# Top-k of the expert routing in three rounds of 4, 4 and 8 units instead of four of 2, 2, 4 and 8

## The edit

The table of rounds has three entries in place of four. All positions follow from it: the rounds start at blocks 0, 28 and 56 in place of 0, 16, 32 and 60, and the last ends at block 108 in place of 112. The number of blocks before the last transposes (`FREE`, 114) stays, as do the units and the order in which they come.

```diff
-ROUND_HEADS = (2, 2, 4, 8)
+ROUND_HEADS = (4, 4, 8)
 N_ROUNDS = len(ROUND_HEADS)
 ROUND_UNIT = [sum(ROUND_HEADS[:r]) for r in range(N_ROUNDS)]
 BUILD_BLOCKS, SOFT_BLOCKS = 2, 2
 ROUND_AT = [6 * ROUND_UNIT[r] + (BUILD_BLOCKS + SOFT_BLOCKS) * r for r in range(N_ROUNDS)]
```

## What the kernel has to compute

```python
q = (ht @ w_q).reshape(T, PEER_HEADS, 2, PEER_HALF)
scores = jnp.einsum('thcd,hckd->thck', q, sub_keys).astype(jnp.float32)
s1, i1 = lax.top_k(scores[:, :, 0], PEER_TOPK)
s2, i2 = lax.top_k(scores[:, :, 1], PEER_TOPK)
cand_s = (s1[..., :, None] + s2[..., None, :]).reshape(T, PEER_HEADS, PEER_TOPK * PEER_TOPK)
...
top_s, pos = lax.top_k(cand_s, PEER_TOPK)
idx = jnp.take_along_axis(cand_i, pos, axis=-1)
g = jax.nn.softmax(top_s, axis=-1)
...
act = jax.nn.gelu(jnp.einsum('pd,phkd->phk', hb, ue))
return jnp.einsum('phk,phkd->pd', gb.astype(hb.dtype) * act, ve)
```

## Where the time went without the edit

| | |
|---|---|
| median of 3 runs | 2282.97 us (2280.43 to 2283.13) |
| the profiled execution's own time | 2284.73 us |
| its span | 2282.9 us |
| PE busy | 2209.1 us (97%) |
| DVE busy | 1829.7 us (80%) |
| ACT busy | 1503.3 us (66%) |
| POOL (GpSimd) busy | 698.7 us (31%) |

### Its profile

How to read it: one execution, slowest core, us unless ns; L and a number is a source line. 1 busy time by engine, 2 the same in 40 slices (tenths; PEclk the granted TensorE clock), 3 DMA queues, 4 the chain that set the end, 5 groups by cost and what they waited for, 6 DMA issues and landing times. The chain is left out here.

```text
span 2282.9 us, 48357 instructions
## 1 busy us (share of the span) xinstructions
PE 2209.1 (97%) x15214; PEld 2071.3 (91%) x15226; DVE 1829.7 (80%) x4218; ACT 1503.3 (66%) x3268; POOL 698.7 (31%) x545
## 2 busy tenths in 40 slices
PE   8999999999999999999999999999999999999998
PEld 8998998988899889999999989989888998999998
DVE  5657776599999889999866677756899988998997
ACT  5577765667767756656566777556777677566555
POOL 0000200047777532233100011000576875322441
PEclk9999999999999999999999999999999999999999
DMA  6555745467777689999754566454677874999995
GB/s 225 195 200 203 242 154 193 154 199 193 195 203 194 167 311 339 340 320 343 233 169 165 200 213 223 160 190 161 191 200 194 207 208 121 349 339 338 329 335 185
DMA packets 191045, 518.23 MB, mean 227 GB/s; under 512 B 56988, under 2 KB 67412, under 8 KB 190676
## 3 DMA queue, kind: packets, MB, share of 16 engines
q1 hardware_dynamic: 123540, 414.76, 52.4%
q0 software_dynamic: 64512, 100.82, 17.5%
q10 hardware_dynamic: 2880, 1.34, 0.2%
HBM read 497.73 MB, written 21.66 MB: 228 GB/s over the span
## 5 line engine op out<-in xcount | busy, mean ns | idle before, releaser
L295 ACT ACTIVATE w_hi<-raw 128x512 fp32r<-128x512 f32 x1512 | 941.0, 629 | 566.0 <-PE banks L400 213.2
L316 DVE TENSOR_TENSOR w_lo<-raw,w_hi 128x512 fp32r<-128x512 f32 x1512 | 1018.5, 686 | 335.7 <-ACT w_hi L295 299.7
L399 PE MATMUL banks<-a_two,w_hi 128*128 128x448 f32 x2032 | 642.5, 374 | 13.4 <-DVE a_two L489 13.1
L361 PE MATMUL banks<-h_two,w_hi 128*128 128x448 f32 x1792 | 586.5, 377 | 15.9 <-DVE w_lo L316 15.8
L1336 POOL DMA_INDIRECT spread_w<-mass,cell_at x256 | 444.9, 1738 | 373.6 <-DVE mass L1721 223.2
L400 PE MATMUL banks<-a_two,w_lo 128*128 128x224 f32 x2032 | 539.0, 265 | 0.0
L362 PE MATMUL banks<-h_two,w_lo 128*128 128x224 f32 x1792 | 476.2, 266 | 0.0
L399 PEld LDWEIGHTS banks<-a_two,w_hi 128*128 128x128 f32 x2032 | 380.6, 187 | 50.4 <-DVE w_lo L316 13.8
L361 PEld LDWEIGHTS banks<-h_two,w_hi 128*128 128x128 f32 x1792 | 336.8, 188 | 57.0 <-DVE w_lo L316 30.2
L400 PEld LDWEIGHTS banks<-a_two,w_lo 128*128 128x128 f32 x2032 | 387.1, 190 | 0.0
L334 PE MATMUL banks<-h_two,w_hi 128*128 128x256 f32 x1312 | 380.1, 290 | 7.0 <-ACT v_swa L817 4.5
(11 more groups left out here) (251 smaller groups left out, 3004.6 us busy)
## 6 DMA issues: line engine op xcount, KB each, us to landing
raw<-stream SPq DMA_DIRECT2D x756, 512.0 KB, 4.1
spread_w<-zeros POOLq DMA_DIRECT2D x32, 512.0 KB, 3.9
h_two<-spread_w POOLq DMA_DIRECT2D x32, 512.0 KB, 7.7
hank<-rel_hankel SPq DMA_DIRECT2D x16, 256.0 KB, 3.4
spread_w<-mass,cell_at POOLq DMA_INDIRECT x256
rel_hankel<-rel_line SPq DMA_DIRECT2D x16, 192.0 KB
hank<-rel_hankel SPq DMA_DIRECT2D x16, 128.0 KB, 2.6
A<-subkeys SPq DMA_DIRECT2D x2, 1024.0 KB, 4.8
```

Source lines behind the costliest of these rows:

```text
L295: act.activation(w_hi[:, (ring % 2) * 2 + k, :], raw[:, slot, sub, 512 * k:512 * k + 512], ACT.Copy).then_inc(w_hi_done, 1)
L316: dve.tensor_tensor(w_lo[:, q, :], raw[:, slot, sub, 512 * k:512 * k + 512], w_hi[:, q, :].bitcast(F32), ALU.subtract).then_inc(w_parts, 1)
L361: pe.matmul(both, hi, h_both, start=first, stop=False)
L399: pe.matmul(both, hi, a_two[:, a, :, N_OWN:SEQ], start=first, stop=False)
```

## Expected

TensorE was taken to set the pace, with GpSimd's serial store list beside it delaying DVE's multiply. Near 17 us per layer, 34 us in two layers, gave 2283 + 34 = 2317 us, range 2306 to 2325.

## Timing with the edit

Run time went up by 1.1%.

| | before | three rounds of 4, 4 and 8 |
|---|---|---|
| median | 2282.44 us (2278.28 to 2283.44, 6 runs) | 2307.49 us (2296.01 to 2318.46, 6 runs) |
| ratio | 1 | 1.0114, 95% interval 1.0099 to 1.0130 |
| span of the profiled execution | 2282.9 us | 2301.2 us |

The runs after the change also lie 22.5 us apart, those before it 5.2 us.

A forecast was written before the change was run, and what follows sets the result against it.

The forecast's parts named there:

- The second round starts twelve blocks later: While the first expert matrix streams: second round starts at block 28, not 16; twelve blocks of 2.52 us are 30 us.
- GpSimd never waits for DVE again, so the end moves as far: GpSimd's store list: last store moves from 782.56 us to about 813 us, or 810 us with some 3 us faster issue.
- The slack and the landing of the fetch: Fetch after the stores: 1.6 us, then 6 to 9 us; tile at about 819 us, DVE's multiply 18 us later.
- What the missing round gives: Top-k work between weight splits: one candidate build and softmax fewer, worth about 2 us per layer at most.
- The group products behind the tile run closer together: Behind DVE's multiply: three group products run closer, about 1 us back; TensorE's restart costs about that much.
- The sum: Whole kernel: near 17 us per layer, 34 us in two layers, less the missing round's gain; 2283 + 34 = 2317 us.
- The opposite outcome: GpSimd's stores catch up most of 30 us, slack hides the rest, missing round gives 4 us: 2279 us; chance of faster 0.03.

The follow-up runs named there:

- run 6: Not a label but a verb and number: three rounds, stores of two units left out, took 2277.75 us; four rounds with the same stores left out, 2283.93 us.

## Review

### Why the prediction was right

The cause of the loss. The 128 indirect stores of the routing weights form one serial list on GpSimd, whose end releases the fetch of the weight tile that DVE must multiply by before the first block of `v`. The first round's weights go out only once the second round has begun, and that moved from block 16 to block 28 of the stream. The first store went from 485.1 to 515.1 us, DVE waited 15.7 us (13.6 in the second layer) for the tile, and TensorE stood 16.6 us with it, against 1.7 us at the same place before. Three runs show that this is the main cause. Holding back only the first store, with four rounds kept, took 2315.28 us, as slow as the change or slower. Three rounds with two units' stores left out took 2277.75 us, against 2283.93 us for four rounds with the same stores left out. Three rounds of 3, 5 and 8 units, whose list starts at 500.4 us, took 2286.63 us.

Point by point, in the first layer:

- **The second round starts twelve blocks later, which was put at 30 us.** Right: the first store is 30.0 us later in the trace.
- **GpSimd never waits for DVE again, so the end moves as far.** Right in kind. It was taken to win back some 3 us; the list went from 297.5 us to 292.7 us (515.1 to 807.8), so it won back 4.8.
- **The slack and the landing of the fetch.** This step was sized wrong. The tile was reckoned to be there 6 to 9 us after the fetch was issued, drawing on the median of 7.7 us, which holds for all 32 fetches, most of them made while `v` streams and the DMA engines are 94% busy. The first fetch goes out when the DMA engines are 19 to 20% busy, and DVE starts 3.9 us after its issue (809.38 to 813.28). An estimate with the same 3.9 us has the tile of the kernel before there at 788.1 us, 13 us ahead of need and not 9; no wait of that kernel shows the landing itself. So the multiply moved by 12.0 us and not by 18: 30.0, less 4.8 of a faster list, less 13.1 of slack, is 12.1. Of the 6 us that were forecast too much, about 3.5 are the landing and 2 the list.
- **What the missing round gives.** Taken as 2 us per layer from TensorE's waits for weight splits. Those fell by 2.0 us (8.1 to 6.1), but the stage, from the first matmul of `u` to the last group product before the tile, shrank from 367.3 to 364.3 us (433.33 to 800.64 before, 432.64 to 796.92 after), and the two kernels with two units' stores left out differ by 3.1 us per layer. So the term was 3 us. In the changed kernel it bought nothing: DVE arrived earlier at a wait that ended no earlier, which is why the wait of 15.7 us is longer than the 12.0 us by which the multiply moved.
- **The group products behind the tile run closer together, about 1 us back, and the restart costs as much.** Near enough: the first block of `v` starts 11.3 us later (806.02 to 817.27) where the multiply was 12.0 us later, and at the end of that stream the first layer is 12.3 us behind (1132.5 to 1144.8). TensorE's granted clock, in stretches of 4 us (length, PE busy, PEclk, DMA share, GB/s), shows the restart:

```profile
800.00:804.00 4.00, 0.62 (x6) 0.89 0.19 0
804.00:808.00 4.00, 0.00 (x0) 0.50 0.19 0
808.00:812.00 4.00, 0.00 (x0) 0.50 0.40 77
812.00:816.00 4.00, 0.00 (x0) 0.50 0.99 369
816.00:820.00 4.00, 2.73 (x9) 0.50 0.91 328
820.00:824.00 4.00, 4.00 (x16) 0.55 0.92 302
824.00:828.00 4.00, 4.00 (x27) 1.00 0.75 243
```

  TensorE had finished its last group product at 800.6 us. The clock was at its lower level, 1.2 GHz, from 804 us on, through the rest of the wait, the first block of `v` and a part of the second. At that level a pair of matmuls took 0.59 us, and 0.31 us at the same place before the change:

```profile
817.99 0.60 PE L399 MATMUL banks<-a_two,w_hi 128*128 128x448 f32 x1
818.58 0.60 PE L399 MATMUL banks<-a_two,w_hi 128*128 128x448 f32 x1
...
806.43 0.37 PE L399 MATMUL banks<-a_two,w_hi 128*128 128x448 f32 x1
806.74 0.37 PE L399 MATMUL banks<-a_two,w_hi 128*128 128x448 f32 x1
```

  The eight pairs of the first block make that about 2 us, of which 1 us is left at the end of the stream; the three group products run together gave 0.8 us back. The Trainium skill, page "TensorE: Matmul & The Clock Gate", section "Part 1: The HAM clock gate", says that the clock has just these two states and that idling brings the lower. The rows agree: each stretch shows 1.00, 0.50 or, where the clock changed inside it, a mean of the two.
- **The sum.** It has two slips of its own. The multiply's 18 us, less 1 for the group products and plus 1 for the restart, are 18 us and were written as 17; and what the missing round gives was named as something to take off, but 34 us were added in full. The forecast was 34 us in two layers, against 25 us in the median and 18.3 us between the profiled executions, of which the one after the change is among the shorter runs. The sign and the mechanism held; the time to land of the first fetch is the term that made it too large, and the list's own catch-up comes next. That the median still falls inside the range is in part luck: it lies 1.5 us above the lower bound, and three of the six runs lie below it. The opposite outcome, that the list catches up most of the 30 us and the slack hides the rest, needed a catch-up of 17 us; the list gave 5.

The second layer splits the same way, once its times are counted from its own start. Its `u` begins 9.4 us later than before (1567.2 to 1576.6) and not 12.3, so the stages between the layers won back 2.9 us, for a reason that no run here isolates. Counted from there, the first store is 30.7 us later, the list 7.2 us shorter (297.7 to 290.5), and its last store landed 0.9 us sooner; the slack was 11.6 us, by the same 3.9 us of landing. That leaves 11.0 us, and with the 9.4 us it makes the 20.4 us by which the multiply came later (1934.72 to 1955.12). At the end of `v` the second layer is 18.3 us behind (2269.4 to 2287.7).

### What to carry to other kernels

An engine that issues a serial list has a start and an end, and a reordering elsewhere that delays only its first entry delays its end by nearly as much: here the start moved by 30.0 us and the end by 25.2. Before regrouping work for less overhead, look for the consumer of the first group's result and add up its list: here 3 us of overhead per layer were removed and 30 us of start time were given for it, against some 13 us of slack. None of the runs with the full list gained by the regrouping: rounds of 3, 5 and 8 units were still 3 us slower than the four rounds. Only with a quarter of the stores left out did three rounds run 6 us faster than four. Rounds of 2, 6 and 8, which would leave the first store where it was, were not run.

### What was unexpected in the hardware

- The kernels in which DVE waits for the list vary more. The changed kernel's six runs span 2296.0 to 2318.5 us, the four with the list held back 2305.9 to 2321.1 and the ten with 3, 5 and 8 units 2281.4 to 2294.5; before the change 25 runs span 2278.7 to 2286.4 us. In the changed kernel the mean granted clock goes with it: 0.991 in the shortest run, 0.986 in the longest. An estimate from these, as time at half clock (twice the missing share of the span), is about 41 us against 65 us, a difference of 24 us for 22.5 us of time. So the runs seem to differ by how long TensorE stood; only one of them has a trace, so this is inferred and not shown.
- The list's length isn't fixed. For the same 128 stores it was 297.5 and 297.7 us before, 292.7 and 290.5 us with three rounds, 291.4 and 302.2 us with the list held back, 298.4 and 298.9 us with 3, 5 and 8: 2.3 to 2.4 us per store, of which 1.54 us is the shortest issue seen. Between units GpSimd waited for the stores to land, 26.8 us in 7 waits in the first layer before and 20.3 us after. The Trainium skill, page "DMA: Bandwidth & Descriptors", section "Anatomy of one DMA — SWDGE (gpsimd) path", puts most of a transfer's fixed cost of about 2 us in the receipt of the write. The wait of 1.61 us behind the last store's issue, on quiet queues, is of that size; no row here splits it into its parts. While weights streamed, waits of up to 6.33 us were seen.
- A 512 KB fetch for which DVE stood waiting was used 3.9 to 4.4 us after its issue on quiet queues (3.9 us in both layers of the changed kernel, 4.1 with 3, 5 and 8 units, 4.4 and 4.2 with the list held back), where the median of all such fetches before the change was 7.7 us.
